# Sigmoid and SiLU on ScalarE, alternating PSUM banks in mixing, feed-forward rows turned on VectorE, bounded scatters

## The chip, the cores and the metric

The kernel runs as one launch on one core of one Trainium2 chip. The time is device microseconds of that core. Before the change the median of three runs is 2809.39 us (2807.58 to 2810.41). The execution that the profiler recorded took 2809.19 us; its trace spans 2807.3 us, and the 1.9 us between the two lie outside the recorded instructions.

## What is computed

A trunk of two layers over 1024 tokens of width 1024, all in float32. Layer 0 mixes tokens with windowed attention, layer 1 with a grouped Fourier transform. After each mixer comes a mixture of experts: 64 experts, each token goes to 8 of them, and one shared expert sees every token. Cut to what the change touches:

```
mix_out = mixer(u)                                   # (1024, 1024) @ w, then post-norm
scores  = sigmoid(u2 @ router_w)                     # 64 per token, the best 8 are kept
shared  = (silu(u2 @ sh_gate) * (u2 @ sh_up)) @ sh_down
routed  = sum over the 8 chosen e:  weight_e * (silu(u2 @ gate_e) * (u2 @ up_e)) @ down_e
y       = shared + routed                            # silu(a) = a * sigmoid(a)
x       = LayerNorm(alpha * x + gate * y)
```

A gate, up or down matrix of an expert is 1024 x 256 (or its transpose), 1 MB.

## The kernel before, in words

The stages follow one another: projections and attention (to about 520 us in the trace), mixing of layer 0 (to about 750), experts of layer 0 (to about 1573), the Fourier stage (to about 1692), mixing of layer 1 (to about 1930), experts of layer 1 (to about 2762), and the last sums and norms. Each engine has its instruction stream written out by hand in program order; semaphores tie the streams together. No scheduler moves anything: an instruction waits where it stands, with all that is behind it on its engine.

**Mixing** (`mix`) goes over eight tiles of 128 tokens. TensorE multiplies a tile with the mixing matrix into the PSUM tile `mixY` (L1308), VectorE takes it from there and norms it (`norms`, whose first reading instruction is L320), and TensorE may write the next tile only when that reading is done (the wait on `own`). Then come the shared expert's gate and up products in `mixG` (L1328), the gates (ScalarE's exp of the negated gate at L1259, then VectorE's +1, reciprocal and two products in `hidden`, L1116 to L1120), the turning of the result by TensorE (L1322) and the router's product (L1336). At the end `sc`, 128 x 512 scores, goes through the same exp, +1 and reciprocal.

**Experts** (`experts`) work on rows that are sorted by expert and packed into blocks of 128 rows, padded per expert to multiples of 32. A table fixed in the program says which experts share a block: 71 blocks per layer are written out one by one (T = 71), and what does not fit goes through a loop of blocks at the end (L1842, L1873 and the functions with `over` in their names). Padding rows gather nothing useful, and their results are added with the scatter into rows beyond the last token of `y_scratch`. For block b, each engine does in this order:

- TensorE: gate and up products of block b for the first five of eight k (L1828, SPLIT = 5); then the two 128 x 128 transposes that turn the hidden rows of block b-1 into the PSUM tile `exH` (`turn_hidden`, L1850); the other three k of gate and up; the index product of block b+4 (L1796, `exI`); the down product of block b-1 into `exD` (L1862).
- ScalarE: copies `exH` into `ex_hT` (`turned`, L1766), takes exp of the negated gate (L1761, into `ex_e`), then 16 copies that spread the turned input of block b+2 into `xT` (`move`, L1749).
- VectorE: one-hot of block b+4 (L1564), the turning of the gathered rows of block b+2 by one 128 x 1024 transpose instruction, which turns 32 x 32 squares (L1600); then `hidden`: +1 (L1605), reciprocal (L1606), times gate (L1607), times up (L1609); the indices of block b+4 (L1579 to L1587), the target rows (L1645) and the weighting of block b-1's result (`weigh`, L1638), which frees `exD`.
- GpSimd: gathers the rows of block b+4 (L1529) and adds the rows of block b-1 to `y_scratch` with an indirect DMA (`add`, L1541). Each such scatter waits for the landing of the one before it. The gather already has a bound on its index, the scatter has none. At the start of the next stage `add_last` (L283) adds the last block.
- SyncE: loads weights, 3 MB per expert, into a ring of four slots. Two of these slots lie in `wide_w` and `wide_t`, and show under those names. A load starts when its slot has been used up.

Of the kernel before, what the change touches and what calls it, by code (L numbers as in the profile page):

```python
# [17 lines left out]
ALU = mybir.AluOpType  # L18
ACT = mybir.ActivationFunctionType
# [3 lines left out]
P = 128  # L23
# [179 lines left out]
def trunk(nc, A, out):  # L203
# [9 lines left out]
    with ExitStack() as whole:  # L213
# [762 lines left out]
        def mix(layer, src, w, logits, place, moving, ids, skey, slots, small,  # L976
# [3 lines left out]
            with ExitStack() as ctx:  # L980
# [8 lines left out]
                e = sb("sh_e", [P, FF])  # L989
                hid = sb("sh_h", [P, FF])  # L990
# [41 lines left out]
                psD = ps("mixD", [P, 2, 512])  # L1032
                psP, psC = psY[:, 0], psY[:, 1, 0:2 * E].rearrange("p (a e) -> p a e", a=2)
# [15 lines left out]
                with nc.Block(no_gpsimd_drain=True) as block:  # L1049
# [42 lines left out]
                    def _(dve):  # L1092
                        tt, ts = dve.tensor_tensor, dve.tensor_scalar

                        def norms(t):
# [4 lines left out]
                            link(post_norm(dve, link, r, psY[:].rearrange("p a b -> p (a b)"), z, xs, xs, gate1, lnp, 2 * t + 1))  # L1100
# [12 lines left out]
                        def hidden(t):  # L1113
                            link = Links(dve, hown, t * 3)
# [24 lines left out]
                        link(ts(sc, sc, 1.0, None, ALU.add))  # L1139
                        link(dve.reciprocal(sc, sc))  # L1140
# [91 lines left out]
                    def _(act):  # L1232
                        def move_u(t):
# [50 lines left out]
                        act.activation(sc, logits[:], ACT.Exp, scale=-1.0).then_inc(sc_done, 1)  # L1284
# [124 lines left out]
        def experts(layer, place, moving, ids, skey, ring, slots, small, w_in, wd_in, load_in, load_down, expert, spent,  # L1409
# [7 lines left out]
            with ExitStack() as ctx:  # L1417
# [7 lines left out]
                e = sb("ex_e", [P, FF])  # L1425
                hid = sb("ex_h", [P, 2, FF])
                hT = sb("ex_hT", [P, FF])
# [11 lines left out]
                psI, psH = ps("exI", [P, 512]), ps("exH", [P, 512])  # L1439
# [4 lines left out]
                H_mm, hT_done, d_mm, y_done, out_idx = (sem(n) for n in ("H_mm", "ex_hT_done", "ex_d_mm", "ex_y_done", "out_idx"))  # L1444
# [985 lines left out]
```

## Time and profile before

| what | before |
| --- | --- |
| median of three runs | 2809.39 us |
| profiled execution | 2809.19 us |
| its span | 2807.3 us |
| TensorE busy | 2681.7 us (96%) |
| VectorE busy | 1872.4 us (67%) |
| ScalarE busy | 1415.9 us (50%) |
| GpSimd busy | 504.2 us (18%) |
| moved by DMA | 705.64 MB |

Busy times are those of instructions that compute; waiting for a semaphore and issuing a DMA don't count. TensorE's own time is modelled: neighbouring rows may overlap by a fraction of a microsecond, so distances between starts tell more than durations. PE is TensorE's matmuls, PEld its weight loads, DVE VectorE, ACT ScalarE, POOL GpSimd. A tile's name stands without its buffer number. In the rows a group of equal instructions that follow one another is one row with its count. A float32 matmul or TensorE transpose counts as two instructions in the trace, and as one in the listings of program order below; a tile of mixing is 32 instructions in the trace and 16 there.

### The profile page before, as it was taken

Reading aid. Unit: us, or ns where it says so; the run is one execution under the profiler, and the core shown is the slowest. Engines: PE = TensorE matmul, PEld = TensorE weight load, DVE = VectorE, ACT = ScalarE, POOL = GpSimd, SP = SyncE. Lnnn points to the kernel's source line nnn. Section 1 sums busy time; section 2 is a strip of 40 time slices with the busy share of each in tenths; the row PEclk is TensorE's granted clock in tenths of the full one; section 3 lists DMA queues with packets and bytes.
Section 4 is the critical chain, followed back from the end, with each engine's and each line's share of the span. In section 5 each row is a group of like instructions: output and inputs, shape, how many; then the busy total and the mean of one; then the engine's idle time right before and its main releaser. Section 6 shows DMA issues by size and latency. Waiting matters only on the chain. (4 is left out here: it accounts for less than half of the span.)

```text
span 2807.3 us, 40611 instructions
## 1 busy us (share of the span) xinstructions
PE 2681.7 (96%) x13994; PEld 1210.3 (43%) x13995; DVE 1872.4 (67%) x3463; ACT 1415.9 (50%) x3310; POOL 504.2 (18%) x404
## 2 busy tenths in 40 slices
PE   7999999999899999999999798997999999999996
PEld 2444666445333443434434374443433334333332
DVE  4996666576667666667666645766676667666656
ACT  1113666343166666666666242322666666666651
POOL 0000000110022222222222211100222222222222
PEclk9999999999999999999999999998999999999998
DMA  9777400201499999999999722016999999998996
GB/s 367 259 267 206 156 16 9 81 30 48 193 352 340 334 309 344 353 351 337 369 333 344 224 98 88 30 53 266 324 301 354 305 376 347 341 376 290 323 349 209
DMA packets 147094, 705.64 MB, mean 251 GB/s; under 512 B 18987, under 2 KB 24363, under 8 KB 94665
## 3 DMA queue, kind: packets, MB, share of 16 engines
q1 hardware_dynamic: 104252, 556.14, 50.7%
q0 software_dynamic: 42336, 144.81, 20.8%
q8 instruction: 113, 1.85, 0.3%
q10 hardware_dynamic: 304, 2.11, 0.2%
q14 instruction: 89, 0.73, 0.1%
HBM read 597.50 MB, written 114.84 MB: 254 GB/s over the span
## 5 line engine op out<-in xcount | busy, mean ns | idle before, releaser
L1749 ACT ACTIVATE xT<-xt_blocks 32x256 f32<-32x256 f32 x2208 | 913.8, 414 | 43.1 <-DVE xt_blocks L1600 15.5
L1828 PE MATMUL exG<-ring,xT 128*32 128x512 f32 (+2 forms) x2352 | 699.7, 597 | 3.1 <-DMA ring<-in_exp_w_up_dram 3.0
L1828 PEld LDWEIGHTS exG<-ring,xT 128*32 128x32 f32 (+2 forms) x2352 | 231.5, 140 | 308.5 <-issue 304.6
L1862 PE MATMUL exD<-ring,ex_hT 128*32 128x512 f32 (+2 forms) x1176 | 355.6, 605 | 2.4 <-DVE wide_w L1638 2.4
L1828 PE MATMUL exG<-wide_w,xT 128*32 128x512 f32 (+2 forms) x1072 | 330.5, 599 | 1.5 <-DMA ring<-in_exp_w_up_dram 1.5
L1605 DVE TENSOR_SCALAR ex_e<-ex_e 128x256 f32<-128x256 f32 x142 | 42.2, 297 | 426.5 <-ACT ex_e L1761 415.2
L1541 POOL DMA_INDIRECT y_scratch<-wide_w,idx_out x142 | 232.2, 1635 | 523.2 <-DMA y_scratch<-wide_w,idx_out 446.0
L1828 PE MATMUL exG<-wide_t,xT 128*32 128x512 f32 (+2 forms) x1024 | 322.4, 599 | 1.8 <-DVE xT L1594 1.8
L1529 POOL DMA_INDIRECT wide_t<-u_scratch,idx x144 | 150.1, 1042 | 742.7 <-DVEq L1589 611.8
L1606 DVE RECIPROCAL ex_e<-ex_e 128x256 f32<-128x256 f32 x142 | 248.9, 1753 | 4.8
L1308 PE MATMUL mixY<-wide_w,wide_t 128*128 128x512 f32 x512 | 226.1, 600 | 13.1 <-DVE mod L320 6.8
L1761 ACT ACTIVATE ex_e<-exG 128x256 f32<-128x256 f32 x142 | 54.5, 384 | 314.7 <-PE exG L1828 312.4
L1638 DVE SCALAR_TENSOR_TENSOR wide_w<-exD,w_all,mod 128x1024 f32<-128x1024 f32 x142 | 182.3, 1284 | 10.6 <-PE exD L1862 9.6
L1600 DVE STREAM_TRANSPOSE xt_blocks<-wide_t 128x1024 f32<-128x1024 f32 x138 | 171.8, 1245 | 26.1 <-ACT xT L1749 16.4
L1564 DVE TENSOR_TENSOR mod<-place,slots 128x1024 bf16<-128x1024 f32 (+3 forms) x196 | 174.1, 912 | 4.5 <-PEq L234 3.6
L1862 PEld LDWEIGHTS exD<-ring,ex_hT 128*32 128x32 f32 (+2 forms) x1176 | 116.1, 141 | 128.9 <-issue 128.0
L1862 PE MATMUL exD<-wide_w,ex_hT 128*32 128x512 f32 (+2 forms) x536 | 164.2, 597 | 0.0
L1828 PEld LDWEIGHTS exG<-wide_w,xT 128*32 128x32 f32 (+2 forms) x1072 | 103.5, 136 | 140.2 <-issue 140.2
L793 DVE TENSOR_REDUCE mx<-pair 128x1 f32<-128x640 f32 (+1 forms) x128 | 100.6, 787 | 94.4 <-PE pair L921 94.4
L1862 PE MATMUL exD<-wide_t,ex_hT 128*32 128x512 f32 (+2 forms) x512 | 162.1, 601 | 0.0
L1766 ACT ACTIVATE ex_hT<-exH 128x256 f32<-128x256 f32 x144 | 55.3, 384 | 210.6 <-PE exH L1850 210.6
L1239 ACT ACTIVATE u2T<-mod 32x256 f32<-32x256 f32 x224 | 92.7, 414 | 125.6 <-DVE mod L1111 123.0
(367 smaller groups left out, 3483.7 us busy)
## 6 DMA issues: line engine op xcount, KB each, us to landing
ring<-in_exp_w_gate_dram SPq DMA_DIRECT2D x64, 1024.0 KB
ring<-in_exp_w_up_dram SPq DMA_DIRECT2D x64, 1024.0 KB
ring<-in_exp_w_down_dram SPq DMA_DIRECT2D x64, 1024.0 KB
wide_t<-in_exp_w_gate_dram SPq DMA_DIRECT2D x34, 1024.0 KB
wide_t<-in_exp_w_up_dram SPq DMA_DIRECT2D x34, 1024.0 KB
wide_t<-in_exp_w_down_dram SPq DMA_DIRECT2D x34, 1024.0 KB
wide_w<-in_exp_w_gate_dram SPq DMA_DIRECT2D x32, 1024.0 KB
wide_w<-in_exp_w_up_dram SPq DMA_DIRECT2D x32, 1024.0 KB
```

Source lines behind the costliest of these rows:

```text
L793: dve.tensor_reduce(mx[:, p % 2, j:j + 1], halves_of(p, pair[p % 2])[j], AX, ALU.max).then_inc(own, 1)
L1239: last = act.activation(uT[m * UNIT:(m + 1) * UNIT, t % DEEP, :, a * UNIT:(a + 1) * UNIT], parts[a * UNIT:(a + 1) * UNIT, m], ACT.Copy)
L1308: last = pe.matmul(psY[:, c], src[:, k, t * P:(t + 1) * P], w[:, k, c * 512:(c + 1) * 512], start=k == 0, stop=k == KT - 1)
L1529: pool.indirect_dma_start(out=xg[:, par], out_offset=None, in_=u_dram, in_offset=bass.IndirectOffsetOnAxis(ap=idx[:, par:par + 1], axis=0) ...
L1541: pool.indirect_dma_start(out=y_dram[layer], out_offset=bass.IndirectOffsetOnAxis(ap=idx_out[:, par:par + 1], axis=0), in_=yo[:, par], in_ ...
L1564: last = dve.tensor_tensor(hot[:, par, :, at:at + n], place[:, :, r:r + 1].to_broadcast([P, NT, n]), slots[:, start:start + n].unsqueeze(1 ...
L1600: dve.transpose(xt[:], xg[:, par]).then_inc(blocks_done, 1)
L1606: link(dve.reciprocal(e[:], e[:]))
L1638: dve.scalar_tensor_tensor(out=yo[:, par], in0=psD[:].rearrange("p a b -> p (a b)"), scalar=w_all[:, ds(b, 1)], in1=gate2, op0=ALU.mult, o ...
L1749: last = act.activation(xT[m * UNIT:(m + 1) * UNIT, par, :, a * UNIT:(a + 1) * UNIT], parts[a * UNIT:(a + 1) * UNIT, m], ACT.Copy)
L1828: last = pe.matmul(psG[par][p:p + m], xT[:, par, k, p:p + m], ring[s % RING][:, 0:2, k * FF:(k + 1) * FF], start=k == 0, stop=k == KT - 1)
L1862: last = pe.matmul(psD[p:p + m, c], hT[:, k * P + p:k * P + p + m], ring[s % RING][:, 2, k * D + c * 512:k * D + (c + 1) * 512], start=k = ...
```

## The change

There are four edits. In the mixing stage the exp of the negated gate becomes the sigmoid function, so that +1 and reciprocal go; the PSUM tile `mixY` alternates with `mixT`, so that TensorE waits for the tile before the last. In the experts the exp becomes the SiLU function, and the +1, the reciprocal and the product with the gate go; the hidden rows are turned by 16 transpose instructions of VectorE (`spread`), each of which turns 2 squares of 32 x 32, straight into `ex_hT`, which now has two buffers, while `turn_hidden` on TensorE and `turned` on ScalarE go, and gate and up are no longer divided. The two scatters get a bound on the index. A first activation at the start of each mixing and experts stage calls the function once on one column of ones; its result, `first_use`, is read by nobody. In the compiled program there are five loads of a function table on ScalarE, where there was one.

```diff
@@ add_last, and the same two arguments in add
-    in_=held[:, 0], in_offset=None, compute_op=ALU.add).then_inc(last_added, 16)
+    in_=held[:, 0], in_offset=None, bounds_check=2 * SEQ - 1, oob_is_err=False,
+    compute_op=ALU.add).then_inc(last_added, 16)
@@ mix
+    mixed_in = [psY[:], psT[:].rearrange("p (a k) c -> p a (k c)", a=2)]
...
 def norms(t):
-    link(post_norm(dve, link, r, psY[:].rearrange("p a b -> p (a b)"), z, xs, xs, gate1, lnp, 2 * t + 1))
+    link(post_norm(dve, link, r, mixed_in[t % 2].rearrange("p a b -> p (a b)"), z, xs, xs, gate1, lnp, 2 * t + 1))
...
 def hidden(t):
     dve.wait_ge(e_done, t + 1)
-    link(ts(e[:], e[:], 1.0, None, ALU.add))
-    link(dve.reciprocal(e[:], e[:]))
     link(tt(e[:], psG[:, 0], e[:], ALU.mult))
...
-    link(ts(sc, sc, 1.0, None, ALU.add))
-    link(dve.reciprocal(sc, sc))
...
+    act.activation(first_use[:], ones[:, 0:1], ACT.Sigmoid)
...
-    act.activation(e[:], psG[:, 0], ACT.Exp, scale=-1.0).then_inc(e_done, 1)
+    act.activation(e[:], psG[:, 0], ACT.Sigmoid).then_inc(e_done, 1)
...
 def mixed(t):
-    if t >= 1:
-        pe.wait_ge(own, 9 * (t - 1) + 1)
+    if t >= 2:
+        pe.wait_ge(own, 9 * (t - 2) + 1)
     for c in range(2):
         for k in range(KT):
-            last = pe.matmul(psY[:, c], src[:, k, t * P:(t + 1) * P], w[:, k, c * 512:(c + 1) * 512],
+            last = pe.matmul(mixed_in[t % 2][:, c], src[:, k, t * P:(t + 1) * P], w[:, k, c * 512:(c + 1) * 512],
@@ experts
-    hT = sb("ex_hT", [P, FF])
+    hT = sb("ex_hT", [P, 2, FF])
...
-def hidden(b, par, lag):
-    link = Links(dve, h_own, b * 3)
+def hidden(b, par):
     dve.wait_ge(e_done, b + 1)
-    link(dve.tensor_scalar(e[:], e[:], 1.0, None, ALU.add))
-    link(dve.reciprocal(e[:], e[:]))
-    link(dve.tensor_tensor(e[:], psG[par][:, 0], e[:], ALU.mult))
-    after(dve, H_mm, b, lag)
+    at_least(dve, hT_done, b - 1)
     dve.tensor_tensor(hid[:, par]..., e[:]..., psG[par][:, 1]..., ALU.mult).then_inc(h_done, 1)
+def spread(b, par, free):
+    dve.wait_ge(h_done, b + 1)
+    at_least(dve, d_mm, free)
+    for a in range(Q):
+        for m in range(Q):
+            last = dve.transpose(
+                hT[m * UNIT:(m + 1) * UNIT, par].rearrange("p (k t) -> p k t", k=FK)[:, :, a * UNIT:(a + 1) * UNIT],
+                hid[a * UNIT:(a + 1) * UNIT, par].rearrange("t (k p) -> t k p", k=FK)[:, :, m * UNIT:(m + 1) * UNIT])
+    last.then_inc(hT_done, 1)
...
     with dve.Fori(0, blocks(dve)) as i:
         onehot_over(T + 1 + i, i + 1, 1)
         hidden_over(T + i, i)
+        spread(T + i, GP, T + 1 + i)
         indices(T + 1 + i, GP, 1)
...
-    act.activation(e[:], psG[par][:, 0], ACT.Exp, scale=-1.0).then_inc(e_done, 1)
+    act.activation(e[:], psG[par][:, 0], ACT.Silu).then_inc(e_done, 1)
-def turned(b):
-    act.wait_ge(H_mm, b + 1)
-    act.wait_ge(d_mm, b + 1)
-    act.activation(hT[:], psH[:, 0:FF], ACT.Copy).then_inc(hT_done, 1)
...
-def turn_hidden(b, par):
-    pe.wait_ge(h_done, b + 1)
-    after(pe, hT_done, b, 1)
-    for k in range(FK):
-        last = pe.transpose(psH[:, k * P:(k + 1) * P], hid[:, par, k * P:(k + 1) * P], ident[:])
-    last.then_inc(H_mm, 1)
...
-    gate_up(b, par, range(SPLIT))
-    turn_hidden(b - 1, 1 - par)
-    gate_up(b, par, range(SPLIT, KT))
+    gate_up(b, par)
```

The order of TensorE's instructions in the blocks at the start of the experts, before the change; `exG` is gate and up, `exH` the turned hidden rows, `exI` the indices, `exD` the down product, and 32 x 512 rows are pieces of a block that several experts share:

```order
L1862 MATMUL exD<-wide_t,ex_hT 128x512 x4
L1828 MATMUL exG_9<-ring,xT 32x512 x20
L1850 MATMUL exH<-ident,ex_h 128x128 x2
L1828 MATMUL exG_9<-ring,xT 32x512 x12
L1796 MATMUL exI<-moving,mod 64x6 x16
L1862 MATMUL exD<-wide_w,ex_hT 128x512 x4
L1828 MATMUL exG_9<-ring,xT 128x512 x5
L1850 MATMUL exH<-ident,ex_h 128x128 x2
L1828 MATMUL exG_9<-ring,xT 128x512 x3
```

The same blocks on TensorE after the change:

```order
L1856 MATMUL exD<-wide_t,ex_hT 128x512 x4
L1830 MATMUL exG_9<-ring,xT 32x512 x32
L1799 MATMUL exI<-moving,mod 64x6 x16
L1856 MATMUL exD<-wide_w,ex_hT 128x512 x4
L1830 MATMUL exG_9<-ring,xT 128x512 x8
```

The two transposes between the parts of gate and up are gone, and these parts stand in one row; nothing else on TensorE changes its place.

The order of VectorE's instructions in one block of the experts before the change, from the turning of the gathered rows to the one of the next block's indices:

```order
L1600 STREAM_TRANSPOSE xt_blocks<-wide_t 128x1024
L1605 TENSOR_SCALAR ex_e<-ex_e 128x256
L1606 RECIPROCAL ex_e<-ex_e 128x256
L1607 TENSOR_TENSOR ex_e<-exG_9,ex_e 128x256
L1609 TENSOR_TENSOR ex_h<-ex_e,exG_9 128x128x2
L1579 COPY pick<-exI 128x6
```

The same stretch on VectorE after the change:

```order
L1603 STREAM_TRANSPOSE xt_blocks<-wide_t 128x1024
L1608 TENSOR_TENSOR ex_h<-ex_e,exG_9 128x128x2
L1618 STREAM_TRANSPOSE ex_hT<-ex_h 32x2x32 x16
L1582 COPY pick<-exI 128x6
L1583 TENSOR_REDUCE w_all<-pick 128x1
```

Three instructions before the last product are gone, and 16 transposes stand between this product and the indices of block b+4.

The order of TensorE's instructions at the start of a mixing stage before the change, where 16 instructions are a tile:

```order
L1308 MATMUL mixY<-wide_w,wide_t 128x512 x48
L1336 MATMUL mixR<-w_router,u2T 128x64 x8
L1308 MATMUL mixY<-wide_w,wide_t 128x512 x16
L1336 MATMUL mixR<-w_router,u2T 128x64 x8
L1308 MATMUL mixY<-wide_w,wide_t 128x512 x16
```

The same start of mixing after the change:

```order
L1309 MATMUL mixY<-wide_w,wide_t 128x512 x16
L1309 MATMUL mixT<-wide_w,wide_t 128x512 x16
L1309 MATMUL mixY<-wide_w,wide_t 128x512 x16
L1337 MATMUL mixR<-w_router,u2T 128x64 x8
L1309 MATMUL mixT<-wide_w,wide_t 128x512 x16
```

The instructions keep their places; every second tile is written to `mixT`.

## Rows read from the trace of the kernel before

**Rows 1.** The page's head: busy us (share of the span) and instructions of each engine
```profile
PE 2681.7 (96%) x13994; PEld 1210.3 (43%) x13995; DVE 1872.4 (67%) x3463; ACT 1415.9 (50%) x3310; POOL 504.2 (18%) x404
```

**Rows 2.** Stretches: experts of both layers, and two of 20 us
```profile
core 0: us, PE busy (x) PEld busy (x) DVE busy (x) ACT busy (x) POOL busy (x), PEclk, DMA share, GB/s
753.60:1541.30 787.70, 780.31 (x4450) 306.20 (x4450) 534.30 (x1026) 510.78 (x1244) 184.19 (x139) 0.99 0.98 345
1933.70:2728.30 794.60, 783.68 (x4490) 306.65 (x4491) 534.05 (x1025) 510.81 (x1244) 186.26 (x139) 0.99 0.97 340
1280.00:1300.00 20.00, 20.00 (x73) 8.64 (x72) 13.29 (x27) 13.20 (x33) 4.50 (x4) 1.00 0.87 260
1300.00:1320.00 20.00, 20.00 (x136) 7.93 (x135) 13.43 (x23) 12.77 (x32) 4.93 (x4) 1.00 1.03 381
```

**Rows 3.** Timeline of TensorE, two blocks: start us, us, what [idle before <-releaser]
```profile
1199.81 2.75 PE L1828 MATMUL exG<-ring,xT 128*64 128x512 f32 x12
1202.49 0.44 PE L1850 MATMUL exH<-ident,ex_h 128*128 128x128 f32 x2
1202.86 2.79 PE L1828 MATMUL exG<-ring,xT 128*64 128x512 f32 x12
...
1209.32 4.45 PE L1828 MATMUL exG<-wide_t,xT 128*128 128x512 f32 x10
1213.61 0.38 PE L1850 MATMUL exH<-ident,ex_h 128*128 128x128 f32 x2
1213.83 2.74 PE L1828 MATMUL exG<-wide_t,xT 128*128 128x512 f32 x6
```

**Rows 4.** Timeline of VectorE in one block of the experts
```profile
1206.12 0.29 DVE L1605 TENSOR_SCALAR ex_e<-ex_e 128x256 f32<-128x256 f32 x1 [3.21 <-ACT ex_e L1761]
...
1208.69 0.61 DVE L1609 TENSOR_TENSOR ex_h<-ex_e,exG 128x256 f32<-128x256 f32 x1
...
1213.01 1.25 DVE L1600 STREAM_TRANSPOSE xt_blocks<-wide_t 128x1024 f32<-128x1024 f32 x1 [0.18 <-ACT xT L1749]
1217.02 0.29 DVE L1605 TENSOR_SCALAR ex_e<-ex_e 128x256 f32<-128x256 f32 x1 [2.77 <-ACT ex_e L1761]
```

**Rows 5.** Timeline of VectorE, small instructions at the end of mixing
```profile
711.07 0.20 DVE L1161 TENSOR_TENSOR wide_w<-wide_w 128x64 f32<-128x64 f32 x1
...
712.26 1.11 DVE L1166 MAX8 wide_w<-wide_w 128x8 f32<-128x64 f32 x8
```

**Rows 6.** Mixing of layer 0: waits (total us, times, longest), VectorE's timeline, tile 5
```profile
PE mixY L1308 <- DVE mod L320: 3.4, 3, 1.5
PE mixR L1322 <- DVE sh_h L1120: 2.4, 3, 1.3
...
619.91 1.23 DVE L320 TENSOR_TENSOR mod<-mixY,mod 128x1024 f32<-128x1024 f32 x1 [4.88 <-PE mixY L1308]
```

**Rows 7.** Timelines at the overflow blocks that end the two layers' experts
```profile
1565.68 0.60 DVE L1621 TENSOR_TENSOR ex_h<-ex_e,exG 128x256 f32<-128x256 f32 x1 [0.47 <-PE exG L1842]
...
1567.29 1.10 PE L1873 MATMUL exD<-wide_t,ex_hT 128*128 128x512 f32 x2 [0.52 <-issue]
...
2759.76 1.24 PE L1816 MATMUL exX<-ident,wide_t 128*128 128x128 f32 x8 [2.28 <-DMA wide_t<-u_scratch,idx]
```

**Rows 8.** Waits for weights (experts of layer 1) and for scatters (whole span)
```profile
PE exG L1828 <- DMA ring<-in_exp_w_up_dram: 3.0, 1, 3.0
...
POOL y_scratch L1541 <- DMA y_scratch<-wide_w,idx_out: 446.0, 102, 10.1
```

**Rows 9.** ScalarE: table load (line group), waits as mixing and experts 0 begin
```profile
L580 ACT ACT_TABLE_LOAD x1 | 1.3, 1283 | 0.7 <-PEq L2420 0.7
...
ACT u2T L1239 <- DVE mod L1111: 57.7, 4, 31.5
...
ACT xT L1756 <- PE exX L1816: 17.5, 2, 11.0
```

**Rows 10.** Where the Fourier stage reads the finished sums
```profile
1592.47 1.12 PE L276 MATMUL f_banks<-wide_t,pairs 128*64 128x512 f32 x2 [3.91 <-DMA wide_t<-y_scratch]
```

More of the change, by code:

```diff
@@ L1438, in experts @@
                 psD = ps("exD", [P, 2, 512])
-                psI, psH = ps("exI", [P, 512]), ps("exH", [P, 512])
+                psI = ps("exI", [P, 512])
                 hot_done, idx_own, idx_done = (own_sems[n] for n in ("hot_done", "idx_own", "idx_done"))
@@ L1541, in add @@
                             pool.indirect_dma_start(out=y_dram[layer], out_offset=bass.IndirectOffsetOnAxis(ap=idx_out[:, par:par + 1], axis=0),
-                                                    in_=yo[:, par], in_offset=None, compute_op=ALU.add).then_inc(added, 16)
+                                                    in_=yo[:, par], in_offset=None, bounds_check=2 * SEQ - 1, oob_is_err=False,
+                                                    compute_op=ALU.add).then_inc(added, 16)
                         for b in range(1, AHEAD):
@@ L1611, in hidden @@
                                               psG[par][:, 1].rearrange("t (p k) -> t p k", k=FK), ALU.mult).then_inc(h_done, 1)
+                        def spread(b, par, free):
[7 more added lines that the diff above has]
+                            last.then_inc(hT_done, 1)
                         def hidden_over(b, i):
-                            link = Links(dve, h_own, b * 3)
                             dve.wait_ge(e_done, b + 1)
-                            link(dve.tensor_scalar(e[:], e[:], 1.0, None, ALU.add))
-                            link(dve.reciprocal(e[:], e[:]))
-                            link(dve.tensor_tensor(e[:], psG[GP][:, 0], e[:], ALU.mult))
                             dve.wait_ge(g_mm, b + 1)
-                            dve.wait_ge(H_mm, b)
+                            dve.wait_ge(hT_done, b)
                             dve.tensor_tensor(hid[:, GP].rearrange("t (k p) -> t p k", k=FK),
@@ L1709, in _ @@
                         indices(4, 0, 2)
-                        hidden(0, 0, 2)
+                        hidden(0, 0)
+                        spread(0, 0, 0)
                         for b in range(1, T):
@@ L1721, in _ @@
                                 turn_blocks(b + 2, par)
-                            hidden(b, par, 2)
+                            hidden(b, par)
+                            spread(b, par, b)
                             if b + 1 == T:
@@ L1772, in _ @@
                         for b in range(1, T):
-                            turned(b - 1)
                             gates(b, b % 2)
@@ L1778, in _ @@
                                 rows(T, T % 2, 2)
-                        turned(T - 1)
                         act.wait_ge(table_in, 16)
@@ L1783, in _ @@
                             act.wait_ge(h_done, T + i)
-                            act.activation(e[:], psG[GP][:, 0], ACT.Exp, scale=-1.0).then_inc(e_done, 1)
-                            turned(T + i)
+                            act.activation(e[:], psG[GP][:, 0], ACT.Silu).then_inc(e_done, 1)
                             rows(T + 1 + i, GP, 1)
@@ L1817, in turn_rows, with gate_up @@
                             last.then_inc(X_mm, 1)
-                        def gate_up(b, par, some):
-                            if some[0] == 0:
-                                for s, _, _, _, _ in turns[b]:
-                                    if first[s] == b:
-                                        pe.wait_ge(w_in[s % RING], 32 * (s // RING + 1))
-                                columns_ready(pe, b)
-                                after(pe, h_done, b, 2)
-                            for k in some:
+                        def gate_up(b, par):
+                            for s, _, _, _, _ in turns[b]:
+                                if first[s] == b:
+                                    pe.wait_ge(w_in[s % RING], 32 * (s // RING + 1))
+                            columns_ready(pe, b)
+                            after(pe, h_done, b, 2)
+                            for k in range(KT):
                                 for s, _, p, m in pieces(turns[b]):
@@ L1829, in gate_up @@
                                                      start=k == 0, stop=k == KT - 1)
-                            if some[-1] == KT - 1:
-                                last.then_inc(g_mm, 1)
+                            last.then_inc(g_mm, 1)
                         def gate_up_over(b, i):
@@ L1872, in down_over @@
                                 for k in range(FK):
-                                    last = pe.matmul(psD[:, c], hT[:, k * P:(k + 1) * P],
+                                    last = pe.matmul(psD[:, c], hT[:, GP, k * P:(k + 1) * P],
                                                      ring[E % RING][:, 2, k * D + c * 512:k * D + (c + 1) * 512],
@@ L1883, in _ @@
                         index(2, 0)
-                        gate_up(0, 0, range(KT))
+                        gate_up(0, 0)
                         turn_rows(1, 1, 16)
@@ L1901, in _ @@
                             down(b - 1)
-                        turn_hidden(T - 1, 1 - GP)
                         down(T - 1)
```

16 lines of the change are left out of this document (9 added, 7 removed).

## The prediction

> **What bounds the kernel now.** I read the page's head first [rows 1]: TensorE is busy for 96% of the span, no other engine for over 67%. That is a mean over stages, so the next view is the one by stretches [rows 2]. Written-out blocks of the experts fill 787.70 and 794.60 us of the 2807.3 us span, and TensorE works for 780.31 and 783.68 us of them, at a granted clock of 0.99. 71 blocks in 787.70 us are 11.1 us per block (11.2 in the other layer). What shortens TensorE's list there shortens the kernel, as long as nothing else needs 11 us per block. VectorE works 534.30 / 71 = 7.5 us per block, ScalarE 510.78 / 71 = 7.2 us. The fourth candidate is the transfers: the DMA engines show a share of 0.98 at a mean of 345 GB/s. Two neighbouring stretches tell how much room that leaves: 260 GB/s in one and 381 in the next, while TensorE has no idle time in either. So 345 GB/s is not the most that the engines move, and their share is no measure of being full. TensorE's waits for weights agree: after the first blocks of layer 1 there is one, of 3.0 us [rows 8]. In mixing, TensorE is the bound too: at tile 5 VectorE waits 4.88 us for its product [rows 6].
>
> **TensorE in the experts.** The two transposes between the parts of gate and up go. In the timeline [rows 3] a block of one expert has them at 1213.61, and the next product comes at 1213.83: they cost 0.22 us, not their 0.38 us of duration. Ten products of that block start within 1213.61 - 1209.32 = 4.29 us, one every 0.43. In the block that two experts share, twelve products of half the rows begin at 1199.81; at two in 0.43 us the next would be due at 1202.39, and it came at 1202.86, so the turn costs 0.47 us there. I read the kinds of block from the program's table: of the 70 blocks per layer after the first, in both layers together, 84 belong to one expert and 56 to several. With 0.22 and 0.46 us (a little under the row) that is 18.5 + 25.8 = 44.2 us. The bounds are 0.22 us for all 140, 30.8 us, and 0.47 for all, 65.8 us; I take the sum by kinds. The turn of the last block (b = 70) stands before a product that waits for `weigh` anyway, so I give nothing for it.
>
> **VectorE must have room.** In each block +1, reciprocal and the product with the gate go, 1206.12 to 1208.69 or 2.57 us [rows 4]. 16 transposes of 32 x 64 come. None is in the trace. The lower bound is 1.25 us, the large transpose [rows 4], which handles the same 1024 columns in one instruction; the upper is 16 times the 0.20 us of an instruction on 64 columns [rows 5], 3.2 us. I take 16 times 1.11 / 8 = 0.139 us, the eight MAX8 that follow one another on 64 columns each [rows 5], so 2.2 us. VectorE then has 7.5 - 2.57 + 2.2 = 7.1 us per block against 11.1 - 0.3 = 10.8. In the block of [rows 4] it idled for 0.18 + 2.77 us, and that cover grows. Behind the 16 transposes stand the indices of block b+4 and `weigh`; 2.2 is less than the 2.57 that went ahead of them, so they come no later, and the down product that reads `ex_hT` stands a whole gate and up product behind. A margin on each transpose: VectorE becomes the bound when 16 of them exceed 10.8 - 4.96 = 5.9 us, 0.37 us each.
>
> The Trainium skill speaks against such small transposes ("VectorE: DVE Perf Modes", section "The TRN2 errata"): a fixed latency is paid per instruction, and tiles of 512 elements or more are advised. By its fixed term of some 150 cycles at 0.96 GHz, one would take (150 + 64) / 0.96 = 223 ns by my estimate, and 16 of them 3.6 us. The block would still hide that, the overflow blocks below would cost 2.8 us more, and the sum would be 2762. The MAX8 rows are on the other side of it, at 139 ns each for 64 columns.
>
> **ScalarE.** Its copy of `exH` goes from each block and the new function takes the place of exp on the same shape; its 7.2 us per block are covered. Four table loads are new, 1.283 us each by the one in the trace [rows 9]. They stand at the start of mixing and of the experts, where ScalarE idles for 31.5 us (waiting for VectorE's first rows) and 11.0 us (waiting for TensorE's turned rows) [rows 9]. I count them at nothing; without that cover they are 5.1 us.
>
> **Mixing.** TensorE waits three times, 3.4 us in all, for VectorE to take a tile out of `mixY`, and three times, 2.4 us, for the shared expert's hidden rows [rows 6]. The first go with the second bank, since VectorE has a tile's time more to read it, 32 instructions of 0.43 us. The second go because +1 and reciprocal leave the chain, two of the three instructions that take 2.57 us on the same shape [rows 4], against a longest wait of 1.3; the scores lose the same two instructions in the same stretch. The same view of layer 1 has the same two rows word for word, so 2 x 5.8 = 11.6 us. The lower bound is 6.8 us, the first kind alone; more than 11.6 I exclude, as VectorE then waits for TensorE.
>
> **What it costs.** In the overflow blocks nothing lies beside the turning. In layer 0 the last product of `hidden` ends at 1565.68 + 0.60 = 1566.28 and the down product starts at 1567.29 [rows 7], 1.01 us by way of TensorE and ScalarE. It becomes 2.2 us of transposes and some 0.15 us of signalling, 1.35 us more. The functions before it give nothing back, because that product waited 0.47 us for TensorE [rows 7]. In layer 1 the last wait is for the gathered rows, 2.28 us [rows 7]; their indices now stand behind the 16 transposes, 2.35 us more. Together +3.7 us, between +0.8 (1.25 us for 16) and +5.7 (3.2 us).
>
> **Transfers.** TensorE asks for weights 44.2 / 1582 = 2.8% faster. There is the wait of 3.0 us already, and some loads land just in time at the start of each layer; I give +2 us, between 0 and the 16 us of the first rival. The bounded scatter saves 2 x (71 x 128 - 8192) = 1792 rows of 4 KB, 7.3 MB of 705.64 MB or 1%. GpSimd waits 446.0 us in 102 scatters for the scatter before [rows 8], but TensorE doesn't wait for them inside the stage. At the Fourier stage TensorE waits 3.91 us for sums read from `y_scratch` [rows 10]; a sooner landing of the last scatters could shorten that wait, a later last block lengthens it. I take zero there, with -3.9 as the other end.
>
> **Sum.** 2809.2 of the profiled execution (span 2807.3 and 1.9 outside, and 0.2 under the median of 2809.39): -44.2 - 11.6 + 3.7 + 2 = -50.1, so **2759 us**. With the bounds of the single terms it is 2750 to 2772.
>
> **The rivals.** (a) *The transfers take over.* For it: the share of 0.98 and the 3.0 us wait. Against: 381 GB/s when asked. If the experts can shrink only by the 1% of bytes that the bounded scatter saves, the 44.2 us become 0.01 x 1582 = 16 us, and with -11.6 and +3.7 the time is 2785; from 2770 to 2799 by how often it holds. (b) *VectorE becomes the bound*, and the kernel is slower. Its place is `spread`: 16 transposes above 0.37 us each, and slower than before from about 0.39, where 4.96 + 16 x 0.39 = 11.2 us per block. If each of an instruction's two squares cost the 0.20 us of a small instruction [rows 5] and a little on top, 0.45 us for both, a block takes 12.2 us: +1.0 x 140 - 8 = some 2940 us. Against it: the large transpose turns 32 columns of all partitions in 0.04 us [rows 4]. (c) *The bound on the index skips nothing*, so this edit doesn't do what it says: rows out of range might still be sent. The transfers are then 1% more in (a)'s direction, and I give +5, so 2764. The gather already has such a bound, but its effect is not to be seen in the trace. (d) *The table loads are seen*: four at 1.283 us add 5.1 us, 2764. The Trainium skill ("ScalarE: Activation LUTs", section "What ACT_TABLE_LOAD costs") sets a switch at about 2.66 us with its drain; four would make 10.6 us, and 2770. The one load of the trace shows the 1.283 us alone.
>
> **How the numbers follow.** The forecast has 0.70, (a) 0.14, (b) 0.06, (c) 0.05, (d) 0.03, and 0.02 is left for no change, where (a) and a dearer `spread` meet. 0.2%, some 5.6 us, is about what a measurement can tell from no change. Faster: 0.70 + 0.14 + 0.05 + 0.03 = 0.92; same 0.02; slower 0.06. The range for 8 of 10 runs from 2747 to 2786: the likeliest case, (c), (d) and half of (a), and a few us below 2750 for the scatter's gain at the Fourier stage.
>
> **What would show it.** In the changed profile a block of one expert should take some 0.2 us less and a shared one 0.5 less, TensorE's rows of gate and up standing in one piece; the experts' stretches about 766 and 772 us with PE still at 98 to 99% of them. The 16 transposes should take about 2.2 us, with idle time of VectorE of over 3 us per block left behind them. The waits of `mixY` and `mixR` for VectorE should be gone, at an unchanged length of the tiles. The four table loads should end before ScalarE's first work of a stage. The forecast is wrong if TensorE's waits for `ring` grow to tens of us, which would be (a), or if TensorE waits for `ex_hT` or VectorE has no idle time in a block, which would be (b).

## The result and the profile after

The changed kernel takes 2792.81 us (median of five runs, 2784.01 to 2796.49), against 2810.25 us of the kernel before in the same session: a ratio of 0.9932 (0.9914 to 0.9950), 17 us less. Forecast were 50 us less, 2759, with a range up to 2786. The direction was right, the size was not. The profiled execution took 2786.61 us with a span of 2784.8, so its stages explain 22.5 us of span; it is the second fastest of the five, which is why this is more than the 17 of the medians.

The stages below run from the first product of one to the first product of the next; an experts' stage is the 70 periods from block 0 to block 70, as in [rows 2], and its end is block 70, the overflow block and what follows up to the next mixing stage or the end of the span.

| us | before | after | difference | forecast |
| --- | --- | --- | --- | --- |
| up to mixing of layer 0 | 520.8 | 519.9 | -0.9 | 0 |
| mixing, layer 0 and 1 | 232.8, 236.4 | 226.7, 228.4 | -14.1 | -11.6 |
| experts, layer 0 and 1 | 787.7, 794.6 | 774.0, 782.5 | -25.8 | -44.2 + 2 |
| their ends and what follows | 155.9, 79.0 | 162.6, 90.7 | +18.4 | +3.7 |

The page's head and its line on transfers, after (to [rows 1]):

```profile
PE 2640.1 (95%) x13706; PEld 1193.0 (43%) x13707; DVE 2028.6 (73%) x5299; ACT 1365.8 (49%) x3174; POOL 504.6 (18%) x404
...
DMA packets 147106, 697.34 MB, mean 250 GB/s; under 512 B 21035, under 2 KB 26411, under 8 KB 94665
```

The experts' stretches after (columns as in [rows 2]):

```profile
746.50:1520.50 774.00, 760.07 (x4312) 296.96 (x4312) 627.86 (x1930) 484.19 (x1175) 183.13 (x138) 0.99 0.97 345
1911.50:2694.00 782.50, 760.24 (x4352) 296.34 (x4353) 628.52 (x1929) 484.19 (x1175) 184.80 (x138) 0.99 0.97 339
```

TensorE's own work fell as forecast, from 780.31 and 783.68 us to 760.07 and 760.24. But its idle time rose from 7.4 and 10.9 us to 13.9 and 22.3, and VectorE works 94 us more in each stage, where the forecast had it work less. The line group of the 16 transposes says why, with busy us and mean ns:

```profile
L1618 DVE STREAM_TRANSPOSE ex_hT<-ex_h 32x64 f32<-32x64 f32 x2304 | 543.5, 236 | 34.5
```

One takes 236 ns, not 139. Next, one block's rows of VectorE and the row of TensorE that waits for them, in a block whose period of 11.3 us became 14.3 (1387.03 to 1401.35). A row of GpSimd, TensorE's products of a block earlier and the granted clock stand with them:

```profile
1383.40 3.70 PE L1856 MATMUL exD<-ring,ex_hT 128*128 128x512 f32 x8
...
1385.20 3.98 DVE L1618 STREAM_TRANSPOSE ex_hT<-ex_h 32x64 f32<-32x64 f32 x16
...
1393.27 0.16 DVE L1651 SCALAR_TENSOR_TENSOR idx_out<-idx_all,e_small 128x1 uint32<-128x1 f32 x1 [3.07 <-DMA y_scratch<-wide_w,idx_out]
1393.36 1.28 DVE L1644 SCALAR_TENSOR_TENSOR wide_w<-exD,w_all,mod 128x1024 f32<-128x1024 f32 x1
1394.56 1.21 DVE L1567 TENSOR_TENSOR mod<-place,slots 128x1024 bf16<-128x1024 f32 x1
...
1394.12 1.58 POOL L1543 DMA_INDIRECT y_scratch<-wide_w,idx_out  x1 [8.72 <-DVE idx_out L1651]
...
1395.83 0.35 PE L1799 MATMUL exI<-moving,mod 128*128 128x6 bf16 x8 [1.73 <-DVE mod L1567]
1396.04 5.38 PE L1856 MATMUL exD<-ring,ex_hT 128*128 128x512 f32 x8
...
1395.80:1401.40 5.60, 5.57 (x20) 2.27 (x24) 5.36 (x18) 4.32 (x11) 1.03 (x1) 0.70 0.96 347
```

Read TensorE and VectorE from the bottom. TensorE waits 1.73 us for a one-hot, and the eight products behind that wait take 5.38 us where eight of the same shape took 3.70 before it, at a granted clock of 0.70: the wait cost nearly twice its length. VectorE makes the one-hot behind `weigh` and the target rows, and there it stood 3.07 us for a scatter to land in `y_scratch`. In the whole trace of before VectorE waited for such a landing once, for 1.0 us, in an overflow block. These two waits over the whole span, before and after (total us, times, longest):

```profile
DVE idx_out L1645 <- DMA y_scratch<-wide_w,idx_out: 1.0, 1, 1.0
PE exI L1796 <- DVE mod L1564: 12.7, 4, 3.6
...
DVE idx_out L1651 <- DMA y_scratch<-wide_w,idx_out: 52.0, 39, 4.2
PE exI L1799 <- DVE mod L1567: 29.3, 19, 5.3
```

After the change, the waits of layer 0's stage and GpSimd's over the whole span:

```profile
PE exI L1799 <- DVE mod L1567: 13.2, 7, 5.3
...
DVE idx_out L1651 <- DMA y_scratch<-wide_w,idx_out: 21.4, 19, 3.1
DVE xt_blocks L1603 <- DMA wide_t<-u_scratch,idx: 18.9, 19, 2.3
...
POOL y_scratch L1543 <- DVE idx_out L1651: 371.5, 45, 9.9
POOL y_scratch L1543 <- DMA y_scratch<-wide_w,idx_out: 316.7, 69, 9.0
```

GpSimd's 446.0 us of waits for the scatter before [rows 8] now stand under two names, and the first name misleads. Such a row names the event that came last. In 45 scatters this is a target row of VectorE, but not the scatter's own: by the semaphore events, in each of the 45 its own had been written over 3.7 us earlier, and the scatter left 0.8 to 1.2 us after the landing of the one before it. The scatter at 1394.12 is one of them. Its target row was done at 1380.19; the landing came at 1393.25, and the same landing released VectorE's next target row at 1393.27, which is the event that is named. Read so, GpSimd waits 688 us for landings in 114 scatters. In the two layers 128 of the 140 scatters that follow another left within 1.2 us of its landing; before the change it was 120.

The ends of the experts (to [rows 7]), layer 0, TensorE's timeline and two stretches with their granted clock:

```profile
1545.52 0.34 PE L1808 MATMUL exI<-moving,mod 128*128 x8
1550.58 5.36 PE L1867 MATMUL exD<-wide_t,ex_hT 128*128 128x512 f32 x8 [4.72 <-issue]
1560.15 1.38 PE L1819 MATMUL exX<-ident,wide_t 128*128 128x128 f32 x8 [4.20 <-DMA wide_t<-u_scratch,idx]
...
1550.50:1556.00 5.50, 5.36 (x8) 2.08 (x8) 3.03 (x14) 0.00 (x0) 1.06 (x1) 0.69 0.64 194
2710.00:2745.00 35.00, 24.86 (x70) 13.36 (x69) 11.92 (x36) 0.98 (x2) 5.74 (x4) 0.70 0.51 130
```

The end of layer 1 before the change:

```profile
2745.00:2780.00 35.00, 27.67 (x99) 12.35 (x99) 15.91 (x30) 5.01 (x11) 5.78 (x7) 0.90 0.64 181
```

TensorE waits 4.72 us for the transposes of the overflow block. The eight products behind take 5.36 us, where they took 3.67 before, at a granted clock of 0.69 of 2.4 GHz, which is a mean over its two levels; in the 35 us at the end of layer 1 it is 0.70, where it was 0.90. The gather behind them comes late too, 4.20 us.

Mixing after (to [rows 6]); rows of TensorE's waits for `mod` and `sh_h` are gone, and VectorE waits for both banks:

```profile
DVE mod L321 <- PE mixY L1309: 22.2, 2, 15.0
DVE mod L321 <- PE mixT L1309: 13.3, 2, 7.1
```

The new table loads (to [rows 9]), at the start of mixing and of the experts, and the wait at the Fourier stage (to [rows 10]):

```profile
519.82 1.28 ACT L1232 ACT_TABLE_LOAD   x1 [2.94 <-PEq L234]
...
741.36 1.28 ACT L1751 ACT_TABLE_LOAD   x1 [1.49 <-PEq L234]
...
PE f_banks L276 <- DMA wide_t<-y_scratch: 0.9, 1, 0.9
```

### The profile page after: what moved, and what is told of

The parts are those of the page before. It is cut to its first block and busy times, and to the rows that moved or that the text cites. A ratio compares the mean times of both kernels' runs of the same rounds, so it can differ in the third digit from the quotient of the medians.

```text
span 2784.8 us, 41729 instructions
## 1 busy us (share of the span) xinstructions
PE 2640.1 (95%) x13706; PEld 1193.0 (43%) x13707; DVE 2028.6 (73%) x5299; ACT 1365.8 (49%) x3174; POOL 504.6 (18%) x404
## 5 line engine op out<-in xcount | busy, mean ns | idle before, releaser
L1830 PE MATMUL exG<-ring,xT 128*32 128x512 f32 (+2 forms) x2352 | 682.0, 596 | 3.9 <-DMA ring<-in_exp_w_up_dram 3.8
L1618 DVE STREAM_TRANSPOSE ex_hT<-ex_h 32x64 f32<-32x64 f32 x2304 | 543.5, 236 | 34.5
L1830 PEld LDWEIGHTS exG<-ring,xT 128*32 128x32 f32 (+2 forms) x2352 | 239.9, 140 | 345.3 <-issue 339.7
L1830 PE MATMUL exG<-wide_w,xT 128*32 128x512 f32 (+2 forms) x1072 | 320.6, 597 | 2.0 <-issue 2.0
L1830 PE MATMUL exG<-wide_t,xT 128*32 128x512 f32 (+2 forms) x1024 | 315.6, 599 | 2.5 <-DVE xT L1597 2.5
L1608 DVE TENSOR_TENSOR ex_h<-ex_e,exG 128x256 f32<-128x256 f32 x142 | 85.3, 601 | 138.4 <-ACT ex_e L1772 135.7
L1830 PEld LDWEIGHTS exG<-wide_t,xT 128*32 128x32 f32 (+2 forms) x1024 | 104.8, 137 | 123.5 <-issue 122.2
L314 POOL TENSOR_TENSOR rstd<-var,halves 128x1 f32<-128x1 f32 x42 | 63.0, 1500 | 439.3 <-DVE var L300 439.3
```

Source lines behind the costliest of these rows:

```text
L1608: dve.tensor_tensor(hid[:, par].rearrange("t (k p) -> t p k", k=FK), e[:].rearrange("t (p k) -> t p k", k=FK), psG[par][:, 1].rearrange("t ...
L1618: last = dve.transpose(hT[m * UNIT:(m + 1) * UNIT, par].rearrange("p (k t) -> p k t", k=FK)[:, :, a * UNIT:(a + 1) * UNIT], hid[a * UNIT:( ...
L1830: last = pe.matmul(psG[par][p:p + m], xT[:, par, k, p:p + m], ring[s % RING][:, 0:2, k * FF:(k + 1) * FF], start=k == 0, stop=k == KT - 1)
```

## The experiments

Three theories of the experts' stages stood to be told apart. **S**: each scatter waits for the landing of the one before it, and this chain takes about 11 us per block, whatever TensorE does. **V**: VectorE's list is too long by its 4 us of transposes. **B**: the transfer engines are full. All times below are medians, ratios are to the kernel before, and the two stretches are those of one profiled execution each; two executions of the same code there differ by up to 6 us (layer 0 of the changed kernel and of the fourth experiment). The changed kernel, the first four, the next four and the last were timed at four different times, each beside the kernel before; the ratios allow for that, the differences of medians don't. A stretch in brackets is under another routing (see the first experiment).

| kernel | us | ratio (95%) | experts, layer 0 and 1 |
| --- | --- | --- | --- |
| changed | 2792.81 | 0.9932 (0.9914 to 0.9950) | 774.0, 782.5 |
| half the scattered rows | 2842.06 | 1.0116 (1.0101 to 1.0131) | 766.6, (775.6) |
| one transpose | 2932.64 | 1.0441 (1.0427 to 1.0454) | 773.2, (770.6) |
| no bounds | 2787.93 | 0.9928 (0.9917 to 0.9940) | 779.3, 782.1 |
| overflow blocks turned by TensorE | 2781.09 | 0.9897 (0.9881 to 0.9912) | 780.0, 784.8 |
| two rows in turn | 2768.07 | 0.9861 (0.9846 to 0.9876) | 767.3, 775.0 |
| both of these | 2764.06 | 0.9848 (0.9834 to 0.9861) | 766.6, 775.2 |
| and indices first | 2761.45 | 0.9831 (0.9817 to 0.9844) | 766.8, 778.3 |
| before, with mixing alone | 2794.36 | 0.9951 (0.9937 to 0.9965) | 787.6, 790.7 |
| that, with two rows in turn | 2794.21 | 0.9952 (0.9938 to 0.9965) | 788.5, 793.7 |

**Half the scattered rows.**

```diff
-    in_=yo[:, par], in_offset=None, bounds_check=2 * SEQ - 1, oob_is_err=False,
+    in_=yo[:, par], in_offset=None, bounds_check=SEQ - 1, oob_is_err=False,
```

> The changed kernel, with the bound of the blocks' scatter halved: rows of the later half of the tokens are left out of the result, so each scatter moves about half of its rows. Changed kernel: 2792.8 us. Theory S (scatters): a scatter waits for the landing of the one before, 10.0 us and a gap of 0.9 make 11 us a block, VectorE waits for it (52.0 us in 39 waits) and is then late with the one-hots for which TensorE waits (29.3 us); with half the rows these waits go and the experts' stretches fall from 774 and 782.5 us to about 766 and 772, some 2775 us in all. Theory V (VectorE's list is too long by itself, 16 transposes at 0.236 us instead of 0.139): the scatters matter little, within 4 us of 2792.8.

The total missed both forecasts, and so does that of the next kernel, for a reason that neither theory had thought of: the routing of layer 1 depends on the result of layer 0, a part of which is left out here and misplaced there, and more blocks of layer 1 go through the slow overflow loop. The line groups of the two kernels count 145 and 150 scatters for the 142 of the changed one:

```profile
L1543 POOL DMA_INDIRECT y_scratch<-wide_w,idx_out x145 | 242.5, 1673 | 283.7 <-DMA y_scratch<-wide_w,idx_out 149.7 <-DVE xt_blocks L1603 47.5 <-issue 39.7
```

```profile
L1543 POOL DMA_INDIRECT y_scratch<-wide_w,idx_out x150 | 241.1, 1608 | 782.2 <-DMA y_scratch<-wide_w,idx_out 407.0 <-DVE idx_out L1646 201.9 <-DVE xt_blocks L1603 90.3
```

Layer 0 has the same blocks in all kernels, so its stage can be compared. Half the rows:

```profile
747.60:1514.20 766.60, 757.19 (x4314) 296.66 (x4315) 629.08 (x1931) 484.06 (x1175) 187.66 (x138) 0.99 0.92 329
```

766.6 us is what S gave, with VectorE's busy time as long as ever (629.08 us). That speaks against V, but not against B, since half the scatters' bytes are gone as well.

**One transpose.**

```diff
-    for a in range(Q):
-        for m in range(Q):
-            last = dve.transpose(...)
-    last.then_inc(hT_done, 1)
+    dve.transpose(hT[:, par], hid[:, par]).then_inc(hT_done, 1)
```

> The changed kernel with one 128 x 256 transpose in place of the 16 of 32 x 64: the squares are turned but not moved to their group of 32 partitions, so the experts' result is wrong, and VectorE saves some 3.5 us in each block. Theory V: TensorE's waits for the one-hots go, the experts fall by 18 us, and the ends of the two layers, where the transposes lie on the path, by some 12: about 2763 us. Theory S: VectorE waits for the scatters by as much more, the stretches of the experts stay within 4 us of 774 and 782.5, and the ends alone give about 2781.

Layer 0's stretch, and VectorE's waits in it:

```profile
746.00:1519.20 773.20, 761.63 (x4312) 299.42 (x4312) 395.38 (x886) 484.14 (x1175) 181.86 (x138) 0.99 0.98 346
```

```profile
DVE idx_out L1646 <- DMA y_scratch<-wide_w,idx_out: 88.3, 22, 5.9
```

VectorE works 395 us instead of 628 and the stage takes 773.2 instead of 774.0. Its waits for landings grow from 21.4 to 88.3 us. In the written-out blocks of layer 0 V has fallen: a shorter list on VectorE only waits longer. Layer 1's stretch is 770.6 us, 11.9 less than the changed kernel's. By itself that would speak for V; but the routing there is another and the scatters land sooner (9.9 us after their issue on the mean, for 10.2), so it decides nothing. The kernel with two rows in turn, below, tests V in both layers.

**No bounds.**

```diff
-    in_=yo[:, par], in_offset=None, bounds_check=2 * SEQ - 1, oob_is_err=False,
+    in_=yo[:, par], in_offset=None,
```

> The changed kernel without the bounds on the two scatters (as before the change), all else kept. Theory S: a scatter has 11% more rows again (9088 per layer for 8192), which lengthens the chain of scatters; the stretches of the experts go up by 4 to 10 us per layer, 2801 to 2813 us. Theory V: no change beyond 4 us. The prediction's rival (c), a bound that skips nothing: no change at all, and the same 705 MB moved, where the changed kernel moved 697.

It moved 705.71 MB, so the bound does skip the padding rows, and rival (c) is false as a fact. But 2787.93 us against 2792.81, with intervals that cover each other: the bound is worth nothing that can be measured. My 4 to 10 us for 11% of the rows were wrong. By the semaphore events in the trace, the median time from a scatter's issue to its landing in layer 0 is 10.5 us before, 10.3 after, 10.5 without bounds and still 9.7 with half the rows; it depends little on the rows.

**Overflow blocks turned by TensorE.** `spread` goes from the overflow loop; TensorE and ScalarE turn and copy there as before the change.

```diff
+    pe.wait_ge(h_done, T + i + 1)
+    pe.wait_ge(hT_done, T + i)
+    for k in range(FK):
+        last = pe.transpose(psH[:, k * P:(k + 1) * P], hid[:, GP, k * P:(k + 1) * P], ident[:])
+    last.then_inc(H_mm, 1)
...
+    act.activation(hT[:, GP], psH[:, 0:FF], ACT.Copy).then_inc(hT_done, 1)
```

> The changed kernel, with the hidden rows of the overflow blocks alone turned by TensorE and copied by ScalarE as before the change. Both theories: the blocks written out stay as they are (774 and 782.5 us), and the ends of the two layers lose the 4.0 us of transposes, TensorE's slower products behind its longer idle time (5.36 us for 8 where they took 3.67) and the later gather: 10 to 14 us less, about 2781 us. If the ends owe their 18 us to something else, less than 5 us.

11.7 us less by the medians, 10 by the ratios, as expected. By the stages of the profiled executions the ends fall by 11.1 us, from 253.3 to 242.2; the stretches of the written-out blocks came out 8.3 us longer in this one, with the same code there. TensorE's timeline at the end of layer 0, with the stretch's granted clock:

```profile
1552.68 0.34 PE L1810 MATMUL exI<-moving,mod 128*128 x8
1553.69 0.44 PE L1903 MATMUL exH<-ident,ex_h 128*128 128x128 f32 x2 [0.67 <-DVE ex_h L1627]
1554.72 3.67 PE L1869 MATMUL exD<-wide_t,ex_hT 128*128 128x512 f32 x8 [0.60 <-issue]
1559.22 1.09 PE L1821 MATMUL exX<-ident,wide_t 128*128 128x128 f32 x8 [0.83 <-DMA wide_t<-u_scratch,idx]
...
1527.70:1564.20 36.50, 27.62 (x171) 14.18 (x171) 16.99 (x50) 2.35 (x5) 7.28 (x5) 1.00 0.57 124
```

The products take 3.67 us again and the clock stays at 1.00: there the 16 transposes do lie on the path, and cost more than their length. TensorE's wait for the gather is 0.83 us here, for 4.20.

**Two rows in turn.** Each token has two rows in `y_scratch`, which the next stage adds anyway; before, the second was used only by the second expert of a shared block. Neighbouring blocks of one expert each now take the two in turn, so that a scatter needs to wait only for the one before the last.

```diff
+whole = [len(turn) == 1 for turn in turns]
+side.append(1 - side[-1] if b and whole[b] and whole[b - 1] else 0)      # for each b
+late = [b >= 1 and not (whole[b] and whole[b - 1]) for b in range(T)]
...
-    at_least(pool, added, b * 16)
+    at_least(pool, added[b % 2], b // 2 * 16)
+    if late[b]:
+        at_least(pool, added[1 - b % 2], (b + 1) // 2 * 16)
```

> The changed kernel with the scatters of neighbouring blocks that belong to one expert each put into the two different rows that a token has in the result's scratch (its even and its odd row, both of which are summed anyway), so that such a scatter waits for the one before the last instead of the last; nothing is left out. Bytes and VectorE's list stay. Theory S (the chain of scatters that wait for each other, 11.1 us each, sets the experts): VectorE's 52 us of waits for landings and most of TensorE's 29 us for the one-hots go, the experts' stretches fall from 774 to 780 and 782 to 785 us to about 766 and 772, the time from 2792.8 to about 2777. Theory B (the transfer engines are simply full: fewer bytes helped when half the rows were left out, not the wait): two scatters at once land later, the stretches stay, within 4 us of 2792.8.

The stretches, and the packets of the page:

```profile
745.20:1512.50 767.30, 757.66 (x4312) 297.18 (x4312) 628.63 (x1929) 484.08 (x1175) 187.66 (x139) 0.99 0.99 349
1901.40:2676.40 775.00, 761.35 (x4353) 297.64 (x4354) 629.14 (x1929) 484.12 (x1175) 185.46 (x139) 0.99 0.98 343
```

```profile
DMA packets 147107, 697.35 MB, mean 252 GB/s; under 512 B 21035, under 2 KB 26411, under 8 KB 94665
```

The two waits over the whole span (to those of the changed kernel above):

```profile
DVE idx_out L1663 <- DMA y_scratch<-wide_w,idx_out: 1.0, 1, 1.0
PE exI L1812 <- DVE mod L1579: 16.3, 4, 5.3
```

24.7 us less than the changed kernel by the medians, 20 by the ratios, with the same bytes, the same VectorE list and a higher rate; S had given 16. Of VectorE's waits for landings, 1.0 us is left of 52.0, and TensorE's for the one-hots fall from 29.3 to 16.3 us, near the 12.7 of before. A scatter lands no sooner than in the changed kernel (median 10.5 us in layer 0, for 10.3), so it isn't the other rows that help. In 28 of 140 cases the next scatter left before the landing of the last, and that was enough. This is S; B has fallen, and with it rival (a) as I had put it. For V there is little left: VectorE's list is as long as ever, and the stretches come to 767.3 and 775.0 us where the prediction had 766 and 772.

**Both of these.** The edits of the last two together.

> The same, and the hidden rows of the overflow blocks turned by TensorE. Theory S: both gains add, 2781 - 16 = 2765 us. Theory B: 2781, as with the overflow blocks alone.

2764.06 us, as S gave, but the two gains don't add in full: TensorE's turn, worth 11.7 us alone, adds 4.0 to the two rows in turn, and the intervals overlap. By the stages the ends fall from 248.7 to 245.2 us only and stay 10.3 above the 234.9 of before. In layer 0 TensorE waits for the gather there instead:

```profile
1547.99 1.97 PE L1834 MATMUL exX<-ident,wide_t 128*128 128x128 f32 x8 [3.93 <-DMA wide_t<-u_scratch,idx]
```

This product starts 6.6 us after the gather's issue at 1541.35, and in the fourth experiment 3.5 us after the one at 1555.68; why the gather takes longer here is not shown.

**Indices first.**

```diff
-    spread(b, par, b)
     if b + AHEAD <= T:
         indices(b + AHEAD, par, 2)
+    spread(b, par, b)
```

> The third kernel here with the indices of a block ahead of the 16 transposes on VectorE, so that its gather starts some 4 us earlier. Theory V (what is left of VectorE's lateness comes from the transposes, by way of the gathers, for whose landing it waits 36.1 us): a few us less than without, 2760. Theory S: the gathers' lateness is the scatters' doing, no change within 3 us of 2765.

2761.45 us, with an interval that covers that of the kernel without: no difference that could be told, and V's remainder isn't shown. The kernel meant by the expectation is the one of both edits above. This one is the fastest by its median, and either of the two beats the kernel before and the changed one.

**Mixing alone, and with two rows in turn.** The kernel before with the edits of mixing; then also with the scatters of the fifth experiment, but with its own experts.

> The kernel before with the edits of mixing alone (sigmoid and alternating banks). By the trace of the changed kernel the two mixing stages lose 6.1 and 8.0 us: 2795 us from 2809. If the experts use up what mixing gains (their transfers start earlier but land no sooner), over 2803.

> The kernel before with the edits of mixing and the two rows for the scatters of neighbouring blocks, but with its own experts: exp, +1, reciprocal, and the turning by TensorE. Theory S: TensorE's list and the chain of scatters lay within 1% of each other before the change (11.25 and 11.2 us a block), so freeing the chain alone gives nothing: 2794 us, as with mixing alone, stretches of 787 and 791 to 795 us. The whole worth of the experts' edits then is the difference to the kernel with both and TensorE's turn in the overflow blocks, 2794 - 2764 = 30 us. If the chain alone had held the experts, 2775 us or less.

2794.36 and 2794.21 us. The first says where the 17 us come from: mixing alone gives 13.4 us, and all the edits of the experts together 1.5 by the medians, 5 by the ratios, whose intervals overlap. The second says that the chain alone held nothing before. Its stretches:

```profile
746.70:1535.20 788.50, 781.06 (x4450) 306.08 (x4450) 533.95 (x1026) 512.04 (x1245) 191.86 (x139) 0.99 0.98 344
1918.60:2712.30 793.70, 783.70 (x4490) 306.80 (x4491) 533.82 (x1025) 512.04 (x1245) 191.79 (x139) 0.99 0.97 340
```

TensorE's 11.25 us per block and the chain's 11.1 to 11.3 (10.3 us from issue to landing on the mean, 10.5 on the median, and 0.8 to the next issue) lay side by side. With the chain free, the edits of the experts are worth 2794.21 - 2764.06 = 30 us.

## Why the prediction was wrong

**The step that failed** is one sentence of the part on transfers: GpSimd waits 446.0 us for the scatter before, "but TensorE doesn't wait for them inside the stage". That was true of the trace and no reason. In 102 of 142 scatters a wait ended with the landing of the one before [rows 8], and 120 of 140 left within 1.2 us of it, so this chain was already working almost without a pause at the pace of the blocks; a chain that is full has no room when the blocks get faster. I read the wait as slack of an engine off the path. Its path back to TensorE was in the code: the target rows on VectorE, then `weigh`, the one-hot and the index product. In place of no wait the runs showed TensorE's waits for the one-hots growing from 12.7 to 29.3 us, with slower products behind some of them. The stretches fell by 25.8 us instead of 42.2. Freeing the chain gave back 14.2 us against the changed kernel's profiled execution, and 22.5 against that of the fourth experiment, which has the same written-out blocks.

The experts' stretches miss their forecast by 16.4 us and the ends by 14.7; mixing gave 2.5 and the start 0.9 more than forecast. These are the 27.7 us between -50.1 and the -22.4 of the stages. Experts and ends together were forecast at -38.5 us and gave -7.4, so most of what the change gained is mixing's.

**TensorE's 44.2 us** were right. Compared block by block between the two traces, 110 of 140 periods are shorter by 0.22 or some 0.51 us, 37.6 in all, and the other 30 are 11.7 us longer. With two rows in turn 131 periods are as due, and these add up to 44.2 us; the other nine are 4.2 us longer.

**VectorE's transposes** were mis-sized: 236 ns instead of 139, and 3.98 us for 16 instead of 2.2, above even my upper bound of 3.2. MAX8 on 64 columns was the wrong neighbour. The estimate from the Trainium skill ("VectorE: DVE Perf Modes", section "The TRN2 errata"), 223 ns, was the better one, and the trace agrees with it within 13 ns. In the written-out blocks the size did no harm that could be shown (one transpose, layer 0: 773.2 against 774.0 us). Rival (b) needed 370 ns each and did not come.

**The ends** were named with +3.7 us and cost 18.4 by the stages, of which TensorE's turn in the overflow blocks gives 11.1 back by the stages, and only 3.5 where the scatters take two rows in turn. The place was right; missing were the true 4 us, the wait of the last `weigh` behind a second `spread`, which grew from 1.25 to 2.89 us in layer 0, and the fall of the granted clock behind TensorE's idle 4.7 us, which the forecast did not have at all. What the rest of the 18.4 us is made of stays open. The wait at the Fourier stage went from 3.91 to 0.9 us, within my bounds; but the blocks ahead of it end later, so no saving is shown in that.

**Mixing** was right in mechanism and a little small: 14.1 us by the stages, 13.4 alone, for 11.6, above which I had excluded anything; where the rest comes from isn't shown. **The table loads** lie where forecast, in ScalarE's idle time. **The wait for weights** did not grow: over layer 1's whole stretch TensorE waits 4.6 us for `ring` before and 3.8 after (the 3.0 of [rows 8] is a part of that stretch), so the +2 did not come.

**Rival (a)** gave 2785 us and a span of 2770 to 2799, where the time fell, with 0.14. Its reason was the bytes, and these aren't it: the kernel with 8.4 MB more is as fast, and the one with the same bytes and two scatters under way is 20 to 25 us faster. The rival that should have stood there is the serial wait, at 11.1 to 11.3 us per block against TensorE's 11.25. That (a)'s range holds the measured time is luck.

**The sums** have four slips. The stretches of [rows 2] are 70 periods, not 71 blocks, so a block takes 11.25 us, not 11.1 (11.35 in the other layer). The lower bound of the ends is 0.39 + 1.4 = 1.8 us by their own terms, not 0.8. The bounds of the single terms, added up, give some 2730 to 2798 us, not 2750 to 2772: with all of them at their worst the measured time was inside. And the bytes that the bound saves left out the overflow blocks: it was 8.3 MB, not 7.3.

## What to carry to other kernels

An engine or a queue that waits in most rounds for its own previous transfer is a chain that is full: set its period beside the block's before you call it slack, since the next bound may lie 1% below the first. Work that moves to an idle engine is cheap only where something runs beside it; in blocks that run alone it lies on the path with its whole length, and the clock of the waiting TensorE may fall as well. A row that names what ended a wait names the last event; look whether the instruction needed it before you follow it. And a kernel that routes by its own results can only be compared before the point where a part of them was left out.

## What the runs showed of the hardware

- A VectorE transpose of 32 x 64 float32 took 236 ns and 16 in a row 3.98 us, while the one of 128 x 1024 takes 1.24 us: small ones cost three times as much for the same number of columns.
- The landing of a scatter of 128 rows of 4 KB, added in place, came some 10 us after its issue beside the weight loads, and half the rows shortened it by less than a tenth.
- Behind 4.72 us of idle TensorE the granted clock was 0.69 over the next products (5.36 us for 3.67), and behind 1.73 us of it 0.70 (5.38 for 3.70); behind idle times of 0.67 and 0.60 us it stayed at 1.00. Behind 2.89 us at the end of layer 0 it stayed at 1.00 in the changed kernel, and behind 2.90 us at the same place in the kernel with both edits it was 0.68 (5.34 us for 3.64): the length of the idle time alone does not tell.
- One landing can release two engines, and the profile's row then names the later event (45 scatters of the changed kernel).
